# Moving the low-half split of the first MLP's first two up tiles from GpSimd to VectorE

## The diff under test

Of each of the tiles UA0 and UA0 + 1, VectorE computes the first 1920 columns of the low half and GpSimd the last 128. Before, VectorE had 256 and 640 of them, and GpSimd 1792 and 1408. Nothing else changes.

```diff
         def lo_columns(t):
 
             if t in (UA0, UA0 + 1):
 
-                return 256 if t == UA0 else 640
+                return 1920
             return 1408 if t < OA0 + 4 else 1280
```

## The program it belongs to

```python
def _sq_relu_mlp(h, w_up, w_down):
    u = h @ w_up
    return (jnp.square(jax.nn.relu(u))) @ w_down

for layer in range(DEPTH):
    if layer < N_A_LAYERS:
        h = h + _fox_attention(_rmsnorm(h, g_attn[layer]), w_in_a[a], b_f[a], gq_a[a], gk_a[a], w_out_a[a])
    else:
        ...
    h = h + _sq_relu_mlp(_rmsnorm(h, g_mlp[layer]), w_up[layer], w_down[layer])
```

## Where the time went without the edit

| | before |
|---|---|
| times of the executions, us | 481.46, 482.81, 530.64 |
| the profiled execution, us | 485.66 |
| its span on the slowest core (core 7) / the range of all cores, us | 483.9 / 474.2 to 483.9 |
| busy on core 7: TensorE, VectorE, ScalarE, GpSimd | 95%, 64%, 47%, 37% |
| chain that ended last: TensorE, VectorE, DMA, ScalarE | 71%, 16%, 9%, 2% |
| granted TensorE clock on core 1, 207 to 221 / 221 to 235 / 235 to 300 us | 1.00 / 0.88 / 1.00 |
| mean of TensorE's product with `w_hi` over `xg_hl` (L1326) | 370 ns |

### Profiler output for the unedited kernel

One profiled execution on the slowest core, in us unless ns is written; L12 is line 12 of the kernel. 1 busy time (PEld: TensorE's weight loads), 2 busy tenths in 40 slices (PEclk: granted clock), 3 DMA queues, 4 the chain that ended last, 5 costly groups with the idle time before them and its releaser, 6 DMA issues.

```text
span 483.9 us, 7263 instructions; the slowest of 8 cores (474.2 to 483.9 us)
## 1 busy us (share of the span) xinstructions
PE 457.3 (95%) x2910; PEld 380.0 (79%) x2910; DVE 312.0 (64%) x459; ACT 228.6 (47%) x371; POOL 178.0 (37%) x97
## 2 busy tenths in 40 slices
PE   5999999999999999987999999999999999999956
PEld 4879999878788889987999999999999675333311
DVE  2877858989979979879799986654662272221000
ACT  3936646665656665248477777444450242100000
POOL 0321423203303203154399999867773300000000
PEclk9999999989979999998999999999999999999997
DMA  7995620250220220259967666767668999999992
GB/s 150 347 307 182 213 87 5 83 153 8 81 88 1 88 88 3 86 175 285 341 242 254 230 236 244 254 205 232 208 227 262 325 337 339 343 343 345 337 322 110
DMA packets 17105, 98.78 MB, mean 204 GB/s; under 512 B 2064, under 2 KB 4512, under 8 KB 5808
## 3 DMA queue, kind: packets, MB, share of 16 engines
q1 hardware_dynamic: 17040, 98.31, 61.2%
q10 hardware_dynamic: 32, 0.02, 0.0%
HBM read 98.04 MB, written 0.28 MB: 203 GB/s over the span
## 4 chain that ended last, share of the span: by engine, by line
PE 71%; DVE 16%; DMA 9%; ACT 2%; issue 1%; SPq 0%; POOL 0%; DVEq 0%
PE ps L1326 23%; PE ps L1327 10%; PE ps L1511 9%; DMA raw<-tiles 9%; PE ps L1231 3%; PE ps L1232 2%; PE ps L1233 2%; PE ps L1215 2%; DVE diag L928 2%; PE ps L1216 2%; PE ps L1217 2%; DVE den L945 2%; PE ps L1583 2%; PE ps L1313 1%; DVE neg_max L925 1%
## 5 line engine op out<-in xcount | busy, mean ns | idle before, releaser
L456 POOL TENSOR_TENSOR w_lo<-raw,w_hi 128x768 fp32r<-128x768 f32 (+3 forms) x47 | 126.0, 2684 | 72.4 <-ACT w_hi L532 71.9
L532 ACT ACTIVATE w_hi<-raw 128x2048 fp32r<-128x2048 f32 x47 | 89.5, 1910 | 36.7 <-PE ps L1327 32.0
L794 DVE TENSOR_TENSOR w_lo<-raw,w_hi 128x1280 fp32r<-128x1280 f32 (+3 forms) x47 | 80.3, 1710 | 28.1 <-ACT w_hi L532 28.0
L1326 PE MATMUL ps<-xg_hl,w_hi 128*128 128x384 f32 x256 | 76.1, 370 | 3.1 <-DVE xg_hl L1031 2.6
L1326 PE MATMUL ps<-r_hl,w_hi 128*128 128x384 f32 x256 | 74.3, 364 | 0.0
L1327 PE MATMUL ps<-xg_hl,w_lo 128*128 128x192 f32 x256 | 65.0, 254 | 0.0
L1327 PE MATMUL ps<-r_hl,w_lo 128*128 128x192 f32 x256 | 64.4, 252 | 0.0
L476 POOL TENSOR_TENSOR k_hl<-c_n,k_hl 64x512 fp32r<-64x512 f32 x16 | 20.6, 1286 | 97.8 <-ACT k_hl L605 96.3
L1326 PEld LDWEIGHTS ps<-xg_hl,w_hi 128*128 128x128 f32 x256 | 49.0, 191 | 3.6 <-DVE xg_hl L1031 2.9
L1327 PEld LDWEIGHTS ps<-xg_hl,w_lo 128*128 128x128 f32 x256 | 49.7, 194 | 0.0
L1327 PEld LDWEIGHTS ps<-r_hl,w_lo 128*128 128x128 f32 x256 | 48.9, 191 | 0.0
(11 more groups left out here) (248 smaller groups left out, 963.8 us busy)
## 6 DMA issues: line engine op xcount, KB each, us to landing
raw<-tiles SPq DMA_DIRECT2D x88, 1024.0 KB, 9.3
x_in<-x SPq DMA_DIRECT2D x2, 512.0 KB, 9.2
x_in<-x SPq DMA_DIRECT2D x1, 768.0 KB, 10.9
h<-x SPq DMA_DIRECT2D x1, 768.0 KB, 17.2
hk<-ext SPq DMA_DIRECT2D x2, 384.0 KB, 7.2
raw<-tiles SPq DMA_DIRECT2D x2, 256.0 KB, 9.7
ctemp<-consts SPq DMA_DIRECT2D x1, 480.0 KB, 10.5
raw<-tiles SPq DMA_DIRECT2D x1, 384.0 KB, 10.8
```

Of the source, the lines that this page charges most:

```text
L456: G.tensor_tensor(w_lo[split_slot(t)][:, c], raw[raw_slot(t)][:, c], w_hi[split_slot(t)][:, c].bitcast(F32), ALU.subtract).then_inc(lo_poo ...
L532: A(w_hi[split_slot(t)][:], raw[raw_slot(t)][:], ACT.Copy).then_inc(w_hi_ready, 1)
L794: V.tensor_tensor(w_lo[split_slot(t)][:, c], raw[raw_slot(t)][:, c], w_hi[split_slot(t)][:, c].bitcast(F32), ALU.subtract).then_inc(lo_dve, 1)
L1326: mm(dst, st_hi, mv, start=start, stop=False)
```

## Timing with the edit

New time over old: 0.9912, so faster.

| | before | after |
|---|---|---|
| median of 13 executions each, us | 481.46 | 476.66 |
| ratio after / before, 95% interval | | 0.9912 (0.9883 to 0.9941) |
| profiled execution, us / span of its slowest core, us | 485.66 / 483.9 | 477.74 / 475.9 |
| spans of the eight cores in it, us | 474.2 to 483.9 | 468.5 to 475.9 |

Two of the 13 executions before, 497.57 and 530.64 us, fell into a slow state of the chip; the ratio, like those of the experiments, leaves such executions out, and without them the median before is 481.02 us. The kernel is 0.9% faster; the interval, times 481.02 us, is a gain of 2.8 to 5.6 us, with 4.2 us by the ratio itself.

A forecast was written before the change was run, and what follows sets the result against it. TensorE was taken to set the pace: the second up tile starts 4.4 us sooner, new wait after it gives back 1 us or so, and the rest follows, a gain of 3 to 4.4 us: 479 us, range 475.8 to 482.3.

The forecast's parts named there:

- its mechanism: At o_low and input_low, VectorE is held off while GpSimd works on a long tensor operation; 128 columns end both holds.
- its two places: TensorE's waits for o_low, 1.50 us, and for input_low, 2.64 us, both for a small VectorE operation.
- the second hold: At the four input_low: 3.62 us, running on until GpSimd's 1408 columns are through at 225.41; expected to go.
- The cost on VectorE: Low halves of UA0 and UA0 + 1: 1920 columns take about 2.2 us; fits for UA0, not quite for UA0 + 1.
- The new waits: 0.9 us before the second up tile; 1 us or so where fold and next low half meet GpSimd's 768-column operations.
- its own two figures: Start of the second up tile: near 225.1 us instead of 229.6, stated as 4.4 us sooner.
- the dip: After the input_low wait, products take 0.57 us, not about 0.37; core 1's clock 0.88 over 14 us, some 1.7 lost.
- The rival: At both tiles the holds stay and VectorE's 2944 added columns, about 3.1 us, fall on the path: 486 us; no separate chance.

The follow-up runs named there:

- second comparison of the two kernels: The kernel before and the changed kernel, both run once more without further edits: 476.69 us against 481.08, ratio 0.9912 (0.9869 to 0.9954).

## Review

### Why the prediction was right

The forecast was 479 us with a range of 475.8 to 482.3, a gain of about 3.8 us from 482.81 us, the median of the three executions known then; the kernel took 476.66 us, 4.4 us less than the 481.02 us of the kernel before, and 4.2 less by the ratio. The forecast of the time is 2.3 us too high, and 1.8 of that is its starting value. The gain, its mechanism and its two places were right; some of the terms were not, and they made up for each other in part.

**The main cause.** Before the change GpSimd was in a long tensor operation, its part of a weight tile's low half, at two moments when TensorE's next input needed a short VectorE operation, and VectorE was held until GpSimd ended. The 128x192 low half of the attention output took 3.37 us instead of 0.36, and four low halves of the MLP's input 3.62 us instead of 1.40; TensorE stood still for 1.50 and 2.64 us. With 128 columns left to it, GpSimd was through before VectorE issued either, and the waits became 0 and 0.42 us. Measured from the attention's last reciprocal on VectorE to TensorE's first product of the down tiles (the MLP's second weight matrix), the kernel went from 88.5 to 85.0 us on the median core, and a second trace of each kernel gave 88.5 and 85.1. Moving the columns of the first up tile alone gave 86.8 us, those of the second alone 86.8: the two halves add up. These 3.5 us are the larger part of the 4.2 and lie within the measured interval of 2.8 to 5.6. The rest cannot be told from what differs by run: from the last down product to the end the kernel before took 109.0 and 107.1 us in its two traces and the changed one 105.7 and 107.0. In the second comparison of the two kernels the mean span of all cores fell by 3.3 us, no more than these 3.5.

**That it is a hold, and not GpSimd's slowness.** The prediction read it so, because the one long VectorE operation ended as GpSimd's did and the other ran on until GpSimd's was through. With every column left where it was, and GpSimd merely made to start on its 1792 of the first up tile after VectorE's short operation, that operation took 0.36 us, and the stretch fell from 88.5 to 86.8 us. The work was the same, and GpSimd's part came later. For the second hold no such run was made; there the trace of before itself shows it. Read by itself, the first of the four low halves of the MLP's input lasts 2.63 us and ends at 225.62, 0.21 us after GpSimd's operation (222.24 to 225.41), just as the attention output's low half ended at 216.19, 0.21 us after GpSimd's at 215.98. VectorE on core 7 before:

```profile
222.52 0.56 DVE L1026 TENSOR_TENSOR h<-h,ps 128x384 f32<-128x384 f32 x1
222.99 2.63 DVE L1031 SCALAR_TENSOR_TENSOR xg_hl<-h,gains,xg_hl 128x192 fp32r<-128x192 f32 x1
```

The first of these rows is an addition that takes one operand (`ps`) from PSUM, the memory that TensorE's products go to, and not from SBUF: it lasted 0.56 us in the midst of GpSimd's operation, as elsewhere. The operations that were stretched in this part of the kernel had both tensor operands in SBUF. The Trainium skill, page "SBUF — State Buffer", section "Who interferes with whom", states it as a rule: a VectorE instruction with two SBUF inputs contends with a GpSimd instruction that reads SBUF, and whoever issues first has the shared ports for the whole instruction. The trace agrees with it: 3.37 us against 0.36.

**The cost on VectorE.** The forecast put 2.2 us on 1920 columns, scaled from 1.62 us for 1408; they took 2.15. It said that the first tile's would fit between the short operation and VectorE's first addition of the attention's output to the stream: they end 0.18 us ahead of it.

**The new waits.** Forecast were 0.9 us ahead of the second up tile and about 1 us behind it; measured were 0.46 and 1.28. The first was too high because the low half was done sooner than forecast: counted from the reciprocal on core 7, 14.1 us instead of 14.5, while TensorE came to it at 13.7 us where the forecast had 13.6. A wait of 0.42 us for the MLP's input, which the forecast did not name, was left. The second new wait comes where VectorE's sum of squares and two low halves meet two GpSimd operations of 768 columns; that block lasts 7.9 us, as it did before (7.8), but TensorE now gets there sooner. On core 7 the second up tile started 4.8 us sooner than before (forecast: 4.4, or 4.5 by its own two figures), the point behind it came 4.7 us sooner (18.8 instead of 23.5 us from the reciprocal), and two tiles on 3.4 us were left.

So the dip cost 0.9 us on the path. In the second trace of the kernel before, two of the three cores without the dip had 87.6 us as well (the third, a core that takes about 1 us more there and in the down products, 88.6). It cost the forecast little, since that counted from when the second up tile started and not from this loss. The dip went with the wait of 2.64 us: with the second tile's columns moved the clock stayed at 1.00 on all eight cores, with the first's alone on one of eight. The wait does not always bring it, though: core 0 had waited 2.65 us.

**The rival.** It had the holds stay and 3.1 us of VectorE's new work fall on the path, for 486 us. The holds went, because GpSimd's operation of 128 columns lasts 0.46 us, and was over before VectorE's was issued.

### What to carry to other kernels

When a short operation shows several times its usual duration, look at what the other engine was doing when it was issued and when that ended; if the ends agree, as here within 0.21 us, suspect that the operation was held and not slow, and let a run that changes the order alone decide. Then the question is not how much work each engine has but what is under way when the path's operation is issued: either shorten the other engine's operation at that moment, or order it behind, which here gave the first half of the gain with no column moved. Add new waits and the clock into such a sum together, for the wait that is taken away may have hidden another one.

### What the runs showed that was not expected

The hold works the other way too. With the order alone changed, GpSimd's 640 columns of the last projection tile took 3.01 us on core 1, where VectorE had started 0.04 us ahead of it on its 1408 columns. In the kernel before, on core 7, the 640 columns of the tile before that took 1.56 us; there VectorE was only in operations of 64x192 when GpSimd's was issued:

```profile
194.74 1.56 POOL L456 TENSOR_TENSOR w_lo<-raw,w_hi 128x640 fp32r<-128x640 f32 x1 [4.14 <-ACT w_hi L532]
```

Taken from the end of VectorE's operation (209.28 + 1.62 = 210.90) to its own (209.32 + 3.01 = 212.33) it worked for 1.43 us, close to the 1.56. So a mean duration of such a group, as the 2684 ns of GpSimd's low halves before, contains the waiting for the other engine.

Nor are two tensor operands in SBUF the only case that was stretched. Earlier in the kernel before, VectorE's product of a 128x64 tile with one column took 1.05 us behind a GpSimd operation, where at 201.09 it took 0.26, and it ended at 187.23 us, 0.05 us after GpSimd's at 187.18:

```profile
185.89 1.29 POOL L476 TENSOR_TENSOR k_hl<-c_n,k_hl 64x512 fp32r<-64x512 f32 x1 [15.84 <-ACT k_hl L605]
186.18 1.05 DVE L927 TENSOR_SCALAR diag<-kept,neg_max 128x64 fp32r<-128x64 f32 x1
```
